# Other places for the sums of weight quarters and for the turning of rows in a fused layer kernel

## The diff under test

The loading, the summing and the storing of the quarters get other places in the stream of weight units: none in block 0's gate/up, one set in its down stage, five in block 1's gate/up, one in block 2's output projection, four in the input projection of block 3. The tuple is (stage, block, unit). The first unit of each pair of "sg" of block 2 waits for its own sums. In the input projection that follows blocks 2 and 3, squares, normalisation and turning come two units earlier. The 16 turning transfers go three to a weight load (two in the last two), from unit 11 on, where four went to a load from unit 13 (11 for the last block).

```diff
@@ -55,12 +55,15 @@
 CHAIN_BANK = {"A": 0, "C": 2, "B": 4}
 
 
-QUARTERS_AT = {("gu", 0, 10): 0, ("gu", 0, 21): 1, ("in", 2, 3): 2, ("in", 2, 11): 3, ("dn", 0, 3): 4, ("dn", 0, 17): 5,
-               ("gu", 1, 3): 6, ("gu", 1, 8): 7, ("gu", 1, 12): 8, ("gu", 1, 16): 9, ("gu", 1, 20): 10}
-SUMS_AT = {("gu", 0, 16): 0, ("out", 1, 2): 1, ("in", 2, 2): 2, ("in", 2, 11): 3, ("dn", 0, 6): 4, ("dn", 0, 18): 5,
-           ("gu", 1, 3): 6, ("gu", 1, 7): 7, ("gu", 1, 11): 8, ("gu", 1, 15): 9, ("gu", 1, 19): 10}
-SUMS_KEPT_AT = {("gu", 0, 17): 0, ("out", 1, 3): 1, ("in", 2, 3): 2, ("in", 2, 12): 3, ("dn", 0, 8): 4, ("dn", 0, 20): 5,
-                ("gu", 1, 4): 6, ("gu", 1, 8): 7, ("gu", 1, 12): 8, ("gu", 1, 16): 9, ("gu", 1, 20): 10}
+QUARTERS_AT = {("dn", 0, 10): 0, ("gu", 1, 2): 1, ("gu", 1, 6): 2, ("gu", 1, 10): 3, ("gu", 1, 14): 4, ("gu", 1, 18): 5,
+               ("out", 2, 1): 6,
+               ("in", 3, 2): 7, ("in", 3, 6): 8, ("in", 3, 10): 9, ("in", 3, 14): 10}
+SUMS_AT = {("dn", 0, 12): 0, ("gu", 1, 2): 1, ("gu", 1, 6): 2, ("gu", 1, 10): 3, ("gu", 1, 14): 4, ("gu", 1, 18): 5,
+           ("out", 2, 3): 6,
+           ("in", 3, 0): 7, ("in", 3, 4): 8, ("in", 3, 8): 9, ("in", 3, 12): 10}
+SUMS_KEPT_AT = {("dn", 0, 14): 0, ("gu", 1, 3): 1, ("gu", 1, 7): 2, ("gu", 1, 11): 3, ("gu", 1, 15): 4, ("gu", 1, 19): 5,
+                ("out", 2, 5): 6,
+                ("in", 3, 1): 7, ("in", 3, 5): 8, ("in", 3, 9): 9, ("in", 3, 13): 10}
 
 
 def sliced(b):
@@ -254,10 +257,7 @@
     return sum(not by_channel(i) and not turned(i) for i in range(q))
 
 
-def turn_pieces(c, k):
-
-    first = 4 * (k - (11 if c == NB - 1 else NIN - 4))
-    return [i for i in range(first, first + 4) if 0 <= i < STRIPS * STRIPS]
+TURN_AT = {11: (0, 1, 2), 12: (3, 4, 5), 13: (6, 7, 8), 14: (9, 10, 11), 15: (12, 13), 16: (14, 15)}
 
 
 def f_chunks(c, k):
@@ -715,8 +715,8 @@
                     sp.wait_ge(fold_made, p + 1)
                     sp.dma_start(w_fold[p], fold[:, p, :]).then_inc(fold_stored[p], 16)
                     sp.wait_ge(fold_stored[p], 16)
-                if key == ("sg", SUMMED + 1, 0, 0):
-                    sp.wait_ge(sums_stored, 16 * PAIRS)
+                if key[0:2] == ("sg", SUMMED + 1) and key[3] == 0:
+                    sp.wait_ge(sums_stored, 16 * (key[2] + 1))
                 if key[0:3] in QUARTERS_AT and key[3:] in ((), (0,)):
                     load_quarters(QUARTERS_AT[key[0:3]])
                 sp.dma_start(raw_of(n), source(n)).then_inc(w_landed[slot(n)], 16)
@@ -880,7 +880,7 @@
                             sp.wait_ge(xn_ready, normalised(norm("F", c) + 1))
                             load_res(x1_v, c - 1)
                         if c:
-                            turn_back(c, turn_pieces(c, j))
+                            turn_back(c, TURN_AT.get(j, ()))
                 if c:
                     for k in range(NF):
                         load("dn", c - 1, k)
@@ -892,7 +892,7 @@
                             sp.wait_ge(xn_ready, normalised(norm("F", c) + 1))
                             load_res(x1_v, c - 1)
                         if c == NB - 1:
-                            turn_back(c, turn_pieces(c, k))
+                            turn_back(c, TURN_AT.get(k, ()))
                 for m in range(PAIRS if sliced(c) else NF):
                     if sliced(c):
                         for i in range(NPROD):
@@ -1695,10 +1695,10 @@
                         if c == 0:
                             for ch in F_AFTER.get(j, ()):
                                 modulate(norm("F", 0), ch)
-                        if j == j0 + 3:
+                        if j == j0 + (1 if sliced(c) else 3):
                             for t in range(NT[c]):
                                 x_square(norm("F", c), t)
-                        if j == j0 + 5:
+                        if j == j0 + (3 if sliced(c) else 5):
                             for t in range(NT[c]):
                                 x_normalise(norm("F", c), t)
                         if c and j >= NIN - 2:
@@ -2372,8 +2372,9 @@
                                 join("mix", c, i)
                         elif j == j0 + 1:
                             residual("mix", c)
-                        if c and j in (j0 + 7, j0 + 8):
-                            for t in range(2 * (j - j0 - 7), min(NT[c], 2 * (j - j0 - 7) + 2)):
+                        first = j0 + (5 if sliced(c) else 7)
+                        if c and j in (first, first + 1):
+                            for t in range(2 * (j - first), min(NT[c], 2 * (j - first) + 2)):
                                 turn_tile(c, t)
                         if c == 0 and j == j0 + 2:
                             gate(1)
```

## The program it belongs to

```python
def _layer(x, c, pool_past, conv_past, sconv_past, start, ...):
    sh1, sc1, gt1, sh2, sc2, gt2 = split(silu(c) @ w_ada + b_ada, 6)
    h = _rmsnorm(x, g_pre_mix) * (1 + sc1) + sh1
    proj = h @ w_in                                   # 1024 -> 2176
    ya = pool_mixer(proj[..., :256])                  # trailing windows 2, 4, 8, 16
    yb = conformer_conv(proj[..., 256:1024])          # GLU, 31 taps, LayerNorm, silu
    yc = short_conv(proj[..., 1024:])                 # 3 taps
    mix = concatenate([ya, yb, yc], axis=-1) @ w_out  # 1024 -> 1024
    x = x + gt1 * _rmsnorm(mix, g_post_mix)
    h = _rmsnorm(x, g_pre_ffn) * (1 + sc2) + sh2
    f = (silu(h @ w_gate) * (h @ w_up)) @ w_down      # 1024 -> 2816 -> 1024
    return x + gt2 * _rmsnorm(f, g_post_ffn)
```

## Baseline

| | |
|---|---|
| time, median of 3 | 2226.88 us (2222.97 to 2229.61) |
| profiled execution, time and span | 2227.35 us, 2224.9 us |
| TensorE busy | 2169.3 us (98%) |
| VectorE busy | 1542.9 us (69%) |
| ScalarE busy | 1016.4 us (46%) |
| high part of a unit (L1357), low part (L1887), mean | 1053 ns, 1219 ns |
| a 31-tap step of 128x512 (L2119), mean | 743 ns |
| weight load of gate/up, 512 KB, issue to landing, median | 4.2 us |
| quarters, 2 MB, and their stored sums, 2 MB, issue to landing, median | 8.4 us, 8.5 us |

### Its profile

One profiled execution on the slowest core, in us unless ns is written; L12 is line 12 of the kernel. 1 busy time (PEld: TensorE's weight loads), 2 busy tenths in 40 slices (PEclk: granted clock), 3 DMA queues, 4 the chain that ended last, 5 costly groups with the idle time before them and its releaser, 6 DMA issues.

```text
span 2224.9 us, 32321 instructions
## 1 busy us (share of the span) xinstructions
PE 2169.3 (98%) x13034; PEld 1947.3 (88%) x13034; DVE 1542.9 (69%) x2217; ACT 1016.4 (46%) x1429; POOL 33.0 (1%) x73
## 2 busy tenths in 40 slices
PE   9999988999999999999999999999999999999998
PEld 5779987887899988789999887899999878999987
DVE  3678966798866648978678487866776437666633
ACT  3455445435424543644465444344554445444422
POOL 0000000000000000000000000000000000000000
PEclk9999999999999999999999999999999999999999
DMA  9856666698698628547766266447765493676642
GB/s 355 322 211 207 246 243 221 234 276 311 251 354 291 224 97 188 188 158 248 271 218 209 97 174 179 143 138 250 249 194 183 142 241 127 224 268 210 223 142 95
DMA packets 209858, 478.45 MB, mean 215 GB/s; under 512 B 78600, under 2 KB 92040, under 8 KB 209325
## 3 DMA queue, kind: packets, MB, share of 16 engines
q1 hardware_dynamic: 188590, 428.81, 57.9%
q10 hardware_dynamic: 21120, 47.58, 5.7%
HBM read 400.84 MB, written 67.63 MB: 211 GB/s over the span
## 4 chain that ended last, share of the span: by engine, by line
PE 79%; DVE 6%; DMA 5%; ACT 2%; SPq 2%; issue 1%; ACTq 0%; DVEq 0%
PE ps L950 78%; DMA raw<-in_w_gu 2%; DVE wlo L1887 2%; SPq L829 1%; DMA raw<-in_w_dn 1%; ACT whi L1357 1%; DVE pr L2119 1%; DMA raw<-w_quarter 0%; DMA raw_more<-w_quarter 0%; DMA raw_more<-in_w_gu 0%; ACT junk L1380 0%; PE ps L980 0%; DMA u<-in_w_ada 0%; DVE s_stage L1881 0%; DVE s_stage L1882 0%
## 5 line engine op out<-in xcount | busy, mean ns | idle before, releaser
L1887 DVE TENSOR_TENSOR wlo<-raw,whi 128x1024 fp32r<-128x1024 f32 x461 | 559.4, 1219 | 323.1 <-ACT whi L1357 322.7
L1357 ACT ACTIVATE whi<-raw 128x1024 fp32r<-128x1024 f32 x461 | 481.8, 1053 | 402.6 <-DMA raw<-w_quarter 111.1
L950 PE MATMUL ps<-c_hi,whi 128*128 128x256 f32 x1544 | 437.5, 283 | 4.9 <-DVE u L1979 3.9
L950 PE MATMUL ps<-c_lo,whi 128*128 128x256 f32 x1544 | 436.9, 283 | 0.0
L950 PE MATMUL ps<-c_hi,wlo 128*128 128x256 f32 x1544 | 436.9, 283 | 0.0
L950 PE MATMUL ps<-h_hi,whi 128*128 128x384 f32 (+2 forms) x1128 | 382.6, 339 | 9.2 <-DVE wlo L1887 5.6
L950 PE MATMUL ps<-h_lo,whi 128*128 128x384 f32 (+2 forms) x1128 | 379.8, 337 | 0.0
L950 PE MATMUL ps<-h_hi,wlo 128*128 128x384 f32 (+2 forms) x1128 | 379.7, 337 | 0.0
L950 PEld LDWEIGHTS ps<-c_hi,whi 128*128 128x128 f32 x1544 | 296.3, 192 | 6.1 <-DVE u L1979 4.5
L950 PEld LDWEIGHTS ps<-c_lo,whi 128*128 128x128 f32 x1544 | 296.4, 192 | 0.2
L950 PEld LDWEIGHTS ps<-c_hi,wlo 128*128 128x128 f32 x1544 | 296.4, 192 | 0.0
(11 more groups left out here) (223 smaller groups left out, 3086.0 us busy)
## 6 DMA issues: line engine op xcount, KB each, us to landing
raw<-w_sums SPq DMA_DIRECT2D x109, 512.0 KB, 3.7
raw<-in_w_mix SPq DMA_DIRECT2D x103, 512.0 KB, 3.9
raw<-in_w_dn SPq DMA_DIRECT2D x91, 512.0 KB, 3.7
raw<-w_quarter SPq DMA_DIRECT2D x84, 512.0 KB, 4.1
raw<-in_w_gu SPq DMA_DIRECT2D x81, 512.0 KB, 4.2
s_stage<-w_quarter SPq DMA_DIRECT2D x11, 2048.0 KB, 8.4
w_sums<-s_stage ACTq DMA_DIRECT2D x11, 2048.0 KB, 8.5
g_mem<-g_out ACTq DMA_DIRECT2D x33, 512.0 KB, 5.3
```

Source lines behind the costliest of these rows:

```text
L950: return nc.tensor.matmul(out, lhsT, rhs, start=start, stop=stop, skip_group_check=True)
L1357: nc.scalar.activation(high_of(n), raw_of(n), ACT.Copy).then_inc(w_hi, 1)
L1887: tt(low_of(n), raw_of(n), high_of(n).bitcast(F32), ALU.subtract).then_inc(w_lo, 1)
```

## Measured

Slower: a run takes 1.3% more time than it did.

The changed kernel takes 2255.89 us (median of 4, 2253.78 to 2257.96) against 2228.23 us of the kernel before: 1.0128 times as long, with a 95% interval of 1.0109 to 1.0148. It is 28 us slower, where 2221 us was forecast. Its profiled execution has a span of 2254.0 us against 2224.9 us.

The account below looks back on a forecast made before the run. The prediction took TensorE to bound the kernel, busy for 98% of the span with about 50 us of recorded waits. Its terms, -10 - 5 - 4 + 10 + 3, summed to -6 us: 2221 us, range 2206 to 2237.

Parts of the forecast that it names:

- I allow 3 us: Block 1's gate/up stage: the distance is one unit pair shorter than before, taken to add 3 us.
- 10 us for block 3's input projection: Block 3's input projection: ScalarE sits before late weights, TensorE waits 2 to 5 us three times, about 10 us added.
- The turning, said to win 4 us: Later blocks: turning earlier and three transfers to a weight load should win some 4 us.
- 10 us back in block 0's gate/up: Block 0's gate/up: sum 0 and two loads of quarters disappear, winning back 10 us, mostly of TensorE's y_pr wait.
- 5 us back in block 0's down stage: Block 0's down stage: one sum and not two, winning back 5 us of TensorE's wait on g_lo.
- The rival that was named: Block 3's projection: sums start late, SyncE is held, turning late; some 22 us lost, 2234 us; no chance of its own.

## Afterwards

### Why the prediction was wrong

The forecast was 2221 us in a range of 2206 to 2237, as a sum of -10, -5, -4, +10 and +3 us. The measured time is 2255.9 us against 2228.2. The main cause: SyncE may load the next quarters only when the sums before have been stored, and it issues in program order, so its weight loads wait along. In block 1's gate/up its queue stands still for 12 to 14 us before four of these loads, where the old kernel had 4 to 8 us, and the weights behind come too late for the in-order queues of ScalarE and VectorE, which split them. Moving only four loads of quarters in the old kernel one pair of weight units earlier lengthened this stage from 186.1 to 208.7 us and the time by 0.80%; the changed kernel has 208.4 us there. That stage (+22.2 us) and the input projection of block 3 (+20.7 us) outweigh what block 0's gate/up won (-18.9 us).

- *"I allow 3 us" for block 1's gate/up, one pair of units less between a sum and the load that waits for it.* This is the step that failed most: it measured 22.2 us. The chain was known: 4.9 us of additions, 8.5 us of store, 8.5 us until the weights behind 2 MB of quarters land. The 3 us were given without a working, and what was missed is what stands behind the late unit on ScalarE and VectorE: the small sums that TensorE needs for the LayerNorm statistics of the next block. 16.8 us of TensorE's 18.9 us idle time there are two waits on such sums, of 6.7 and 10.2 us. ScalarE stood 18.6 us before one late unit. At the longer wait that unit itself was ready 2.2 us after TensorE had run out of split units; the sum came 8 us later still.
- *Part of this is not the distance.* With the loads of quarters one pair later again and the sums left at their new places, the stage took 195.7 us: 12.7 us came back and 9.6 did not. Before four of the loads SyncE's queue then stood still for 6 to 10 us (12 to 14 us in the changed kernel, 4 to 8 us before the corresponding loads of the old one), and in the whole stage it waited 40.1 us for stored sums (59.6 and 25.0 us). Whether the rest is that, or the additions at pairs 14 and 18, the two pairs that the statistics stand in front of, was not separated.
- *10 us for block 3's input projection.* The mechanism was right: ScalarE sits before the late weights and doesn't evacuate, which is 13.9 us of TensorE's waits in that stage. The size was half: 20.7 us. Three parts meet there. With the 2 MB loads and stores of the four sets made small the stage took 100.8 us, with the additions left out 105.6 us, against 114.3 with both and 93.6 us before. Loading the quarters two units later gave nothing (117.0 us): SyncE's wait for stored sums fell from 35.9 to 4.5 us, but it then waited 14.2 us for turned rows, and the turning transfers were slower to issue.
- *The turning, said to win 4 us.* Alone it cost 7 us (2235.9 against 2228.6 us). Block 2's input projection took 99.2 us in place of 92.5: the rows of block 1 are turned no earlier than before, at units 7 and 8, but the transfers that wait for them now stand two weight loads earlier in SyncE's order, and SyncE waits 17.3 us for the rows in place of 7.0. I had not checked the start at unit 11 against the block whose turning did not move. In the changed kernel, where two sets of sums are also gone from this stage, it lost 3.1 us. Where the rows are turned earlier, in block 3's input projection, the stage took 92.5 us in place of 93.6, which is near the scatter.
- *10 us back in block 0's gate/up.* The direction held and the size was double: 18.9 us. Idle time fell by 12.1 us and the same products took 6.7 us less, since TensorE's granted clock went from 0.94 to 1.00. In five kernels with the new places this stage took 133.4 to 136.7 us, in three with the old ones 148.5 to 152.4 us.
- *5 us back in block 0's down stage.* Nothing came: 70.5 us against 68.9, with one set of sums and not two; over all kernels it was 65.8 to 70.5 us with the new places and 67.1 to 70.5 us with the old ones. The gain was read from TensorE's 10.6 us of waits on VectorE's low part of the gated products, said to lie mostly in this stage; only 4.7 us of them did, and they became 6.7 us.
- *Block 2's output projection had no term.* It got one set of sums and took 47.4 us in place of 44.0.

The rival that was named (22 us lost in block 3's projection because SyncE is held for stored sums, 2234 us) had that stage right to 2 us, and SyncE was indeed held there for up to 21 us at a time; it missed the other stage.

### What to carry to other kernels

When loads go out in program order from one queue, a wait in front of one of them is a wait of all behind it, so write the cycle down (here additions, store, next load) and place it by the work that stands behind the late item on each engine, not by the late item's own use. More slack before rare but urgent work, such as the statistics here, is what the traces suggest; it was not tried. If one of several blocks does not move with a change of places, check the new order for that block by itself.

### What the runs showed of the hardware

TensorE's clock followed its stalls. After its 10.2 us wait in block 1's gate/up the granted clock was 0.79 on average over the next 11 us, so part of that stretch ran at the lower of the two levels (1.2 and 2.4 GHz), and then 1.00 again:

```profile
730.10:741.10 11.00, 10.97 (x50) 10.80 (x51) 5.01 (x7) 3.88 (x5) 0.00 (x0) 0.79 0.20 67
741.10:757.90 16.80, 16.80 (x99) 16.80 (x98) 14.68 (x17) 10.75 (x15) 0.00 (x0) 1.00 0.69 241
```

Its busy time shows it: for the same products of the stage 189.5 us against 185.2. Stalls were paid a second time in part, and stalls removed were won in part twice, which is why both the gain in block 0's gate/up (12.1 us idle, 6.7 us busy) and the losses (18.0 us idle and 4.3 us busy in block 1's gate/up, 16.6 and 4.1 us in block 3's input projection) were larger than the idle time alone.
